# A two-layer mixer and expert trunk: key sums one block later, key root ahead, modulation chunks spread over all levels, four lead chunks on TensorE, column sums in three parts

## The diff under test

The sum of the key block b (`kk_sum`) is given to PE after the projection block 9+b instead of 8+b, and DVE takes its result one block later, the last one at the start of `rwkv_inputs`. ACT takes the square root for the keys ahead of the evacuations of `g`; the block `gate_r` 1 moves ahead of the `vres` and `a` blocks on PE and ACT. The 16 modulation steps of `back_work` are dealt 2, 3, 3, 3, 3, 2 instead of 0, 0, 2, 5, 5, 4. PE takes 4 lead chunks instead of 6, DVE 12 instead of 10, the order of the lead DMAs follows, and the two copies of the turned input go from DVE to ACT. The 24 one-column sums of the modulation of a layer's second half are done in three parts of eight, behind the two state products and at the old place, in banks 3 and 4 instead of a turn of the two shared banks.

```diff
--- before.py
+++ after.py
@@ -40,15 +40,16 @@
 VR = slice(64, 80)
 N_RAW = 2
 LEVELS = 6
+MOD_PARTS = ((3, 0, 8), (4, 8, 16), (4, 16, 24))
 ADA_PC, ADA_Z = (12, 8), (0, 2, 4, 6)
 ADA_OUT = 9
 BACK_TAPS = (4, 8, 6, 0, 0, 0)
-BACK_ADA = (0, 0, 2, 5, 5, 4)
+BACK_ADA = (2, 3, 3, 3, 3, 2)
 DECAY = float(np.exp(-0.5))
 PAD_P, PAD_C = 16, CONV_K - 1
 MIX_FILLS = 16
-ADA_LEAD, LEAD_PE = 16, 6
-LEAD_DMAS = ((6, 2), (0, 2), (8, 1), (2, 2), (9, 1), (10, 1), (4, 2), (11, 1), (12, 1), (13, 1), (14, 1), (15, 1))
+ADA_LEAD, LEAD_PE = 16, 4
+LEAD_DMAS = ((4, 2), (6, 2), (0, 2), (8, 1), (9, 1), (2, 2), (10, 1), (11, 1), (12, 1), (13, 1), (14, 1), (15, 1))
 
 
 C_ID, C_ONES, C_BONES, C_TRI_S, C_TRI_I = (P * i for i in range(5))
@@ -283,18 +284,18 @@
         def za_blocks(l):
 
             run = lambda name, first, n: [(l, name, b) for b in range(first, first + n)]
-            order = run("pc", 0, 6) + run("z", 0, NB_RKV + 1 + l) + run("gate_r", 0, 1)
-            order += run("vres", 0, 4 * l) + run("a", 0, 4) + run("g", 0, 4) + run("gate_r", 1, 3)
+            order = run("pc", 0, 6) + run("z", 0, NB_RKV + 1 + l) + run("gate_r", 0, 2)
+            order += run("vres", 0, 4 * l) + run("a", 0, 4) + run("g", 0, 4) + run("gate_r", 2, 2)
             order += run("gate_p", 0, 4) + run("tok_a", 0, 2)
             order += run("gate_p", 4, 2) + run("tok_v", 0, 2)
             order += run("gate_p", 6, 2) + run("akv", 0, 2) + run("mean_c", 0, 1)
             order += run("gate_r", 4, 2) + run("var_c", 0, 1) + run("gate_r", 6, 2)
-            order += run("gate_c", 0, 2) + run("mods", 0, 1) + run("gate_c", 2, KC - 2)
+            order += run("gate_c", 0, KC)
             return order
 
         ZA = {key: n for n, key in enumerate(za_blocks(0) + za_blocks(1))}
         Z_ORDER = list(ZA)
-        BY_DVE, BY_BOTH = ("mean_c", "var_c", "mods"), ("gate_p", "gate_c")
+        BY_DVE, BY_BOTH = ("mean_c", "var_c"), ("gate_p", "gate_c")
         ACT_DONE, DVE_DONE = {}, {}
         for key in ZA:
             if key[1] not in BY_DVE:
@@ -700,6 +701,10 @@
 
             def mixer(l):
                 if l == 0:
+                    for t in range(NT):
+                        act.wait_ge(xt_ps, t + 1)
+                        src = ps_t[:, 1024 * t:1024 * (t + 1)].rearrange("p (k n) -> p k n", n=P)
+                        act.activation(xT[:, :, P * t:P * t + P], src, ACT.Identity).then_inc(x_ready, KC // NT)
                     act.wait_ge(x_ready, KC)
                     act.activation(h_t[:, :], x_t[:, :], ACT.Square, scale=1.0 / 32).then_inc(xsq_ready, KC)
                     root(rstd[:, :])
@@ -734,13 +739,14 @@
                 gate(l, "gate_r", 0)
                 act.wait_ge(sigt_ps, l + 1)
                 act.activation(scr[:, 6144:7168], ps_t[:, 5 * 512:7 * 512], ACT.Sigmoid).then_inc(sigt_ready, 1)
+                gate(l, "gate_r", 1)
                 for b in range(4 * l):
                     evac((l, "vres", b), bon[:, b, :], ACT.Sigmoid, bias=pcol(l, "v0", b))
                 for b in range(4):
                     evac((l, "a", b), a_b[:, b, :], ACT.Sigmoid, bias=pcol(l, "a0", b))
+                root(inv4_t)
                 for b in range(4):
                     evac((l, "g", b), gg[:, b, :])
-                root(inv4_t)
 
                 act.wait_ge(cum_ps, l + 1)
                 act.wait_ge(zd_ready, ZD[l, "kk"] + 4)
@@ -749,7 +755,6 @@
                 act.activation(scr[:, 1024:2048], ps_t[:, 4 * 512:6 * 512], ACT.Exp, scale=DECAY).then_inc(decay_ready, 1)
                 act.wait_ge(decay_used, l + 1)
                 act.activation(scr[:, 0:1024], ps_t[:, 4 * 512:6 * 512], ACT.Exp, scale=-DECAY).then_inc(decay_ready, 1)
-                gate(l, "gate_r", 1)
                 gate(l, "gate_r", 2)
 
                 act.wait_ge(pool_ps, l + 1)
@@ -1019,10 +1024,7 @@
                         chunk, used = ada_ring[:, n % 3, :], ada_free
                     if k == 0 or n == LEAD_PE:
                         if li > 0:
-                            if li == 2:
-                                dve.wait_ge(za_ready, ZA[0, "mods", 0] + 1)
-                            else:
-                                dve.wait_ge(mod_ps, (0 if li == 1 else 2) + (1 if t < 2 else 2))
+                            dve.wait_ge(mod_ps, (0, 1 if t < 2 else 2, 3, 4 if t < 2 else 5)[li])
                         ins = dve.tensor_scalar(acc, chunk, c_silu[:, k:k + 1], None, ALU.mult)
                     else:
                         dve.wait_ge(*((lead_used, n - LEAD_PE) if lead else (ada_free, 3 + n - ADA_LEAD)))
@@ -1044,15 +1046,14 @@
                 c0, c1 = ((0, 16), (16, 24), (0, 24))[2 if part is None else part]
                 o = l * P_W + P_OFF["ada_b"] + 24 * i
                 if li % 2 == 0:
-                    dve.wait_ge(mod_ps, li + part + 1)
+                    dve.wait_ge(mod_ps, (1, 4)[l] + part)
                     bk = 6 if (li, part) == (2, 1) else 7
                     ins = dve.tensor_tensor(mods[:, li, c0:c1], bank(bk, 24)[:, c0:c1], par[:, o + c0:o + c1], ALU.add)
                 else:
-                    dve.wait_ge(za_ready, ZA[l, "mods", 0] + 1)
-                    dve.tensor_tensor(mods[:, li, :], bank(ZA[l, "mods", 0] % 2, 24), par[:, o:o + 24], ALU.add
-                                      ).then_inc(zy_done, 1)
-                    released((l, "mods", 0))
-                    dve.wait_ge(zy_done, zy[0])
+                    dve.wait_ge(mod_ps, (3, 6)[l])
+                    for bk, a, b in MOD_PARTS:
+                        ins = dve.tensor_tensor(mods[:, li, a:b], bank(bk)[:, SEQ + a:SEQ + b], par[:, o + a:o + b], ALU.add)
+                    link(ins)
                     o = l * P_W + P_OFF["norm_g"] + 8 * i
                     dve.scalar_tensor_tensor(out=gain[:, li, :], in0=mods[:, li, 8:16], scalar=1.0,
                                              in1=par[:, o:o + 8], op0=ALU.add, op1=ALU.mult).then_inc(mods_ready, 1)
@@ -1097,6 +1098,9 @@
                 norm_scale(li, gain[:, li, :], hs_ready)
                 if li == 2:
                     finish_mods(2, 1)
+
+            def key_norm(b):
+                dve.tensor_scalar(inv4[:, b, :], take(), 1e-24, None, ALU.max).then_inc(zd_free, 1)
 
             def mix_shift(l):
 
@@ -1124,12 +1128,13 @@
                             link(dve.tensor_copy(v_first[:, :], v))
                         else:
                             link(dve.tensor_tensor(v_first[:, :], v_first[:, :], v, ALU.subtract))
-                    if 9 <= b < 13:
-                        dve.tensor_scalar(inv4[:, b - 9, :], take(), 1e-24, None, ALU.max).then_inc(zd_free, 1)
+                    if 10 <= b < 13:
+                        key_norm(b - 10)
                     if l == 0 and b == 9:
                         finish_mods(0, 1)
 
             def rwkv_inputs(l):
+                key_norm(3)
                 dve.wait_ge(zd_free, zd[0])
                 inverse(inv4_t, None)
                 for b in range(4):
@@ -1480,12 +1485,7 @@
             dve.wait_ge(c_sig_ready, 1)
             dve.tensor_tensor(c_silu[:, :], c_sig[:, :], par[:, P_C:P_C + KC], ALU.mult).then_inc(c_silu_ready, 1)
             dve.wait_ge(c_silu_ready, 1)
-            ada_steps(1)
-            for t in range(NT):
-                dve.wait_ge(xt_ps, t + 1)
-                src = ps_t[:, 1024 * t:1024 * (t + 1)].rearrange("p (k n) -> p k n", n=P)
-                dve.tensor_copy(xT[:, :, P * t:P * t + P], src).then_inc(x_ready, KC // NT)
-            ada_steps(3)
+            ada_steps(KC - LEAD_PE + 2)
             norm_root(0)
             ada_steps(KC - 2)
             finish_mods(0, 0)
@@ -1729,11 +1729,11 @@
                 for k in range(KC):
                     mean_tile(li, k)
 
-            def mod_columns(li, c0, c1, bk):
+            def mod_columns(li, c0, c1, bk, at=0):
 
                 pe.wait_ge(ada_free, 3 + 24 * li + KC * c1 // 8 - ADA_LEAD)
                 for c in range(c0, c1):
-                    last = mm(bank(bk, 24)[:, c:c + 1], ada_acc[:, P * c:P * c + P], cc(C_ONES, 1))
+                    last = mm(bank(bk)[:, at + c:at + c + 1], ada_acc[:, P * c:P * c + P], cc(C_ONES, 1))
                 return last
 
             def mod_sums(li, part=None):
@@ -1773,8 +1773,8 @@
                     w = fill_at(n, P * n_blocks, 0, KC)
                     for b in range(n_blocks):
                         give_za((l, name, at + b), z_parts(w, P * b))
-                        if name == "z" and 8 <= at + b < 12:
-                            kk_sum(l, at + b - 8)
+                        if name == "z" and 9 <= at + b < 13:
+                            kk_sum(l, at + b - 9)
                     at += n_blocks
 
             def kk_sum(l, b):
@@ -2057,6 +2057,10 @@
                             for s in range(2):
                                 out_more(s, g, hf, b, tok_of(vt_, s, g, hf, b), of(rk_t, s, g, hf, b))
 
+                def mod_part(i):
```

(7 more changed lines are left out.)

## The program it belongs to

```python
def _ada(x, c, w, b, g):                      # w: (1024, 3072)
    mod = jax.nn.silu(c) @ w + b
    shift, scale, gate = jnp.split(mod, 3, axis=-1)
    h = _rms(x, g) * (1 + scale[:, None, :]) + shift[:, None, :]
    return h, gate[:, None, :]
...
    kk = hd(k * k_scale)
    kk = kk / jnp.maximum(jnp.sqrt(jnp.sum(kk * kk, axis=-1, keepdims=True)), 1e-12)
    kh = hd(k * (1 + (a - 1) * k_a))
    o = _wkv7_scan(rh, hd(decay), kh, vh, kk, hd(a))
...
for l in range(DEPTH):
    h, gate = _ada(x, c, ada_w[l, 0], ada_b[l, 0], norm_g[l, 0])
    z = h @ w_cat
    ...
    x = x + gate * (merged @ w_o[l])
    h, gate = _ada(x, c, ada_w[l, 1], ada_b[l, 1], norm_g[l, 1])
    y = _swiglu(...) if l % 2 == 0 else _moe(...)
    x = x + gate * y
```

## Baseline

| | before |
| --- | --- |
| time, median of 3 runs | 1991.92 us (1991.11 to 1998.88) |
| profiled execution, own time | 1989.71 us |
| its span | 1987.9 us |
| mean granted PE clock | 0.963 |
| PE busy | 1867.2 us (94%) |
| DVE busy | 1447.8 us (73%) |
| ACT busy | 961.6 us (48%) |
| POOL busy | 103.0 us (5%) |

### One profiled run, no edit

One profiled execution on the slowest core, in us unless ns is written; L12 is line 12 of the kernel. 1 busy time (PEld: TensorE's weight loads), 2 busy tenths in 40 slices (PEclk: granted clock), 3 DMA queues, 4 the chain that ended last, 5 costly groups with the idle time before them and its releaser, 6 DMA issues.

```text
span 1987.9 us, 29379 instructions
## 1 busy us (share of the span) xinstructions
PE 1867.2 (94%) x11566; PEld 1551.2 (78%) x11574; DVE 1447.8 (73%) x1386; ACT 961.6 (48%) x847; POOL 103.0 (5%) x148
## 2 busy tenths in 40 slices
PE   7889987899999889899799999999999999999997
PEld 5767876778878678788688888888888888878886
DVE  5665645665545555643799998999989999899996
ACT  2122211154432131211577777777777777667774
POOL 0401201100003001100000000000000000000000
PEclk8999988999999989899799999999999999999999
DMA  9632334775535312513599998999989999889993
GB/s 381 227 149 86 127 138 166 255 238 180 185 128 199 139 43 81 187 43 127 200 363 366 372 370 298 362 369 368 370 300 362 374 358 375 307 327 360 371 370 130
DMA packets 220746, 504.59 MB, mean 254 GB/s; under 512 B 9904, under 2 KB 36784, under 8 KB 220544
## 3 DMA queue, kind: packets, MB, share of 16 engines
q1 hardware_dynamic: 208480, 460.65, 63.7%
q0 software_dynamic: 12192, 42.86, 6.3%
HBM read 502.43 MB, written 1.05 MB: 253 GB/s over the span
## 4 chain that ended last, share of the span: by engine, by line
PE 81%; DVE 8%; DMA 5%; issue 3%; ACT 3%; POOL 0%; DVEq 0%; SPq 0%; ACTq 0%
PE ps L1675 25%; PE ps L2088 18%; PE ps L2090 17%; PE ps L2089 17%; DMA wide<-in_ada_w 4%; DVE w_lo L1391 2%; DVE wide L1029 1%; PE ps L2104 1%; PE ps L2269 1%; ACT w_hi L843 1%; DMA gate_r<-in_x 0%; DVE h L1083 0%; DVE rstd L1004 0%; PE ps L2120 0%; DVE merged L1646 0%
## 5 line engine op out<-in xcount | busy, mean ns | idle before, releaser
L1391 DVE TENSOR_TENSOR w_lo<-ring,w_hi 128x2048 fp32r<-128x2048 f32 x369 | 840.0, 2290 | 146.3 <-ACT w_hi L843 145.6
L843 ACT ACTIVATE w_hi<-ring 128x2048 fp32r<-128x2048 f32 x369 | 707.6, 1919 | 322.7 <-PE ps L2090 322.7
L2088 PE MATMUL ps<-w_hi,f_hi 128*128 128x512 f32 x1072 | 427.1, 398 | 9.4 <-DVE w_lo L1391 3.9
L2090 PE MATMUL ps<-w_hi,f_lo 128*128 128x512 f32 x1072 | 420.4, 392 | 0.0
L2089 PE MATMUL ps<-w_lo,f_hi 128*128 128x512 f32 x1072 | 419.7, 392 | 0.0
L1675 PE MATMUL ps<-h,ring 128*128 128x256 f32 x1392 | 326.6, 393 | 12.4 <-ACT raw L680 6.6
L1675 PEld LDWEIGHTS ps<-h,ring 128*128 128x128 f32 x1392 | 269.3, 196 | 56.8 <-issue 12.5
L2088 PEld LDWEIGHTS ps<-w_hi,f_hi 128*128 128x128 f32 x1072 | 202.8, 189 | 52.9 <-issue 9.4
L2090 PEld LDWEIGHTS ps<-w_hi,f_lo 128*128 128x128 f32 x1072 | 202.4, 189 | 43.9
L2089 PEld LDWEIGHTS ps<-w_lo,f_hi 128*128 128x128 f32 x1072 | 202.8, 189 | 40.7
L2088 PE MATMUL ps<-w_hi,act_hi 128*128 128x512 f32 x536 | 214.3, 400 | 8.7 <-DVE act_lo L1407 7.9
(11 more groups left out here) (294 smaller groups left out, 1533.3 us busy)
## 6 DMA issues: line engine op xcount, KB each, us to landing
ring<-in_moe_w SPq DMA_DIRECT2D x336, 1024.0 KB, 7.1
ring<-in_w_in SPq DMA_DIRECT2D x20, 2048.0 KB, 9.3
wide<-in_ada_w POOLq DMA_DIRECT2D x80, 512.0 KB, 5.0
ring<-in_ffn_w SPq DMA_DIRECT2D x66, 512.0 KB, 4.5
ring<-in_w_o SPq DMA_DIRECT2D x4, 2048.0 KB, 12.0
scr<-in_ada_w SPq DMA_DIRECT2D x4, 1024.0 KB, 11.1
ring<-in_rwkv_proj SPq DMA_DIRECT2D x2, 2048.0 KB, 8.9
scr<-in_ada_w SPq DMA_DIRECT2D x4, 512.0 KB, 13.4
```

The lines of the kernel that those rows point to most:

```text
L843: act.activation(w_hi[:, slot % N_SPLIT, :], pieces[:, slot, :], ACT.Identity).then_inc(hi_ready, 1)
L1391: dve.tensor_tensor(w_lo[:, slot % N_SPLIT, :], pieces[:, slot, :], w_hi[:, slot % N_SPLIT, :].bitcast(f32), ALU.subtract).then_inc(split_ ...
L2088: pe.matmul(dst, lh, rh, start=first, stop=False, skip_group_check=True)
L2090: return pe.matmul(dst, ll, rh, start=False, stop=last, skip_group_check=True)
```

## On the chip

Faster: a run takes 1.3% less time than it did.

The kernel after takes 1967.13 us (median of 4 runs, 1961.10 to 1968.62) against 1991.51 us before (4 runs). The ratio is 0.9873 with a 95% interval of 0.9829 to 0.9917: faster by 1.3%, about 24 us, where 13 us were predicted.

The account below looks back on a forecast made before the run. The prediction took PE to bound the mixers as well as the experts and aimed at its waits. Its terms, 9 - 1 + 5.9 + 1 = 14.9 us, were kept as 13, for 1979 us, between 1969 and 1990.

Parts of the forecast that it names:

- The recurrence: Last inversion levels, both layers: fewer modulation steps remove most of PE's waits for the g product copies, 9 of 10.9 us.
- The early levels: First two stages of the recurrence: five steps per layer, 6.4 us of DVE, move into some slack; charged 1 us.
- The rival in the prediction: First levels: DVE falls behind, stalling PE at each update in both layers; about 1998 us, slower given 0.06.
- The key sums one block later: Key sums: PE's waits of 3.4 and 2.5 us for the squares go, 5.9 us.
- The key root and the gate block earlier: Root and gate_r 1: the moved block fills a shorter wait but pushes g evacuations and exponential back; counted 0.
- Four lead chunks on PE instead of six: Lead: two chunks fewer save 3.5 us, later chunks 0 and 1 cost about 1.5 us; counted 1 us.
- The column sums in three parts: Modulation column sums: splitting them fills no wait that the profile rows show; counted 0.
- The cut from 14.9 to 13 us: Whole kernel: of the summed gain of 14.9 us the prediction kept 13, for 1979 us.

## Review

### Why the change gave twice what was predicted

The kernel got 24 us faster where 13 us were predicted. The main cause is the spreading of the modulation steps over all six stages of the recurrence (one ahead of the five inversion levels and one in each). With only that done the kernel took 1974.4 us against 1989.2 us, a ratio of 0.9912 (0.9888 to 0.9936). With everything but that done the ratio was 0.9962, against 0.9873 for the whole change. The spreading is worth 14 to 18 us of the 24, by medians and by ratios. The prediction named it as the largest term but sized it at half.

- **The recurrence, predicted 8 us (9 us of waits, less 1 us for the early levels), measured 15 us.** This is the step that failed. The prediction took only the two long waits of PE for DVE's copies of the g product, 7.4 us in layer 0 and 3.5 us in layer 1, and cut these 10.9 us down to 9. With the spreading alone, PE's idle time in the recurrence of both layers fell from 18.3 to 7.8 us, by 10.5 us; with the other parts in place the same edit took it from 20.3 to 8.1 us, by 12.2 us. The long waits went, and so did four small ones of the same chain (0.3 to 0.9 us each, for the convolution norm and the level updates), while stops with no visible cause grew. The cause behind them all is in DVE's program: before, it stood 13.4 us in layer 0 and 12.6 us in layer 1 for chunks that had not landed, in four waits each; with the steps spread it never did. So waits and early levels together were worth 10.5 to 12.2 us in the traces, not 8.
- **What is left of the 15 us is not located.** The prediction had no term for the clock, and in the trace with the spreading alone PE's busy time in the recurrence was 5.7 us lower on the same instructions; eight transposes of layer 1, for instance, took 1.09 us instead of 1.97 us. This is not shown to be an effect of the spreading. The kernel with all parts but the spreading had the lowest busy time of all, 195.5 us, against 198.4 us with the spreading; in the kernel after, the same eight transposes took 1.96 us with no wait ahead of them; and in the experts, where the change touches nothing, PE was busy for 1007.8 us after, for 1010.7 us before and for 1014.2 us with the spreading alone. The Trainium skill, page "TensorE: Matmul & The Clock Gate", section "Part 1: The HAM clock gate", says that the engine's normal state is the slow one and that activity releases it. The traces agree in that they show two levels, 1.97 and 1.09 us for the same work.
- **The early levels, charged with 1 us, measured nothing.** The rival in the prediction, that DVE with eight convolution taps and three steps in a level stalls PE, did not come about. The first level took 24.58 us before and 24.46 us after, the second and third 16.56 and 16.57 us before and 16.57 and 16.59 us after. The second and third before, and then after:

```profile
190.63:207.19 16.56, 16.00 (x243) 14.11 (x241) 12.76 (x22) 3.15 (x6) 2.68 (x2) 1.00 0.35 129
207.19:223.76 16.57, 16.01 (x245) 13.89 (x243) 10.92 (x20) 3.15 (x6) 3.64 (x4) 1.00 0.21 65
```

```profile
185.94:202.51 16.57, 16.02 (x243) 14.12 (x241) 14.67 (x25) 3.15 (x6) 4.16 (x5) 1.00 0.61 208
202.51:219.10 16.59, 16.03 (x246) 13.90 (x245) 12.55 (x21) 3.17 (x7) 4.15 (x5) 1.00 0.34 113
```

  DVE is busy for 14.67 of 16.57 us in the fuller one (the third busy column), so it still fits, with little to spare. The three steps of that level ran in one piece, 4.06 us, on chunks that had landed.
- **Relieving the last level alone is not enough.** With two steps moved out of the last level only, both long waits (7.4 and 3.5 us) vanished and the kernel gained 7.9 us, a ratio of 0.9960 (0.9939 to 0.9980). PE's idle time in the recurrence fell by 5.4 us, half of what the whole spreading gives. The levels with five steps on three ring buffers were still late: DVE waited 9.7 us for chunks in layer 0.
- **The key sums one block later, predicted 5.9 us, measured 6.2 us alone** (ratio 0.9968, 0.9952 to 0.9983). Right: the waits for the squares of the keys were bubbles in a stretch bound by PE, and the waits behind them in that stretch stayed as long as they were.
- **The key root and the gate block earlier, predicted 0, measured 0 alone** (0.9998, 0.9983 to 1.0012). Right in its mechanism: a block of 3.7 us that filled the time ahead of a wait went to fill an earlier one, and the later wait grew from 3.5 to 4.7 us in each layer.
- **Four lead chunks on PE instead of six, predicted 1 us, measured 0 alone** (1.0001, 0.9989 to 1.0013), which does not exclude 1 us. The late landing of chunks 0 and 1 was foreseen at 1.5 us and was 1.5 us. The products behind it took 1.9 us longer than before, which was not foreseen; without any wait there, they took 3.60 us in one trace and 4.27 us in another.
- **The column sums in three parts, predicted 0.** They were not run alone. The product of the four ratios of the parts alone is 0.9879 against 0.9873 for the whole. That leaves about 1 us for them, but the intervals would hide several us either way.
- **The cut from 14.9 to 13 us** had no row behind it and went the wrong way.

Two things stay open. One is the part of the spreading's gain beyond the 10.5 to 12.2 us of idle time. The other is why PE stops for about 2 us at some places where the profile shows no wait. Such stops appear in layer 0 when the longer wait nearby goes, and in layer 1 at the same place in every kernel, with the wait and without.

### What to carry to other kernels

When work of an engine with slack stands between others' steps, give each stage no more of it than its ring of buffers holds ready, here three chunks. Stages with four and five steps turned chunks on their way into waits of DVE, and these into waits of the bounding engine. Count all waits of that chain, the small ones too. Compare idle time and busy time apart, and in more than one trace: PE's busy time on the same instructions moved by several us with the clock, and one trace made it look like an effect of the change. Moving a filler block from one wait to another on the same chain gained nothing that could be measured.

### What the runs showed of the hardware

The length of the last idle time does not tell which clock TensorE gets behind it. In layer 1 before, 61 small matmuls behind a stop of 2.15 us took 2.00 us, about half speed:

```profile
828.43 0.74 PE L1675 MATMUL ps<-rkv,scr 64*64 64x64 f32 x18 [2.15 <-issue]
```

With the lead alone changed the stop was longer, with waits of 1.1 and 0.4 us ahead of it where there were 0.9 and 0.4 us before, and the same matmuls ran at full speed:

```profile
828.10 0.39 PE L1674 MATMUL ps<-rkv,scr 64*64 64x64 f32 x10 [2.34 <-issue]
...
828.34 1.15 PE L1674 MATMUL ps<-rkv 64*64 64x64 f32 x61
```

Near the start of that kernel a wait of 1.47 us, behind only 3.65 us of work, was followed by eight matmuls in 5.50 us that took 3.60 us before. Behind waits of 2.8 us and more for DVE's copies, the eight transposes took 1.97 us in both layers of all five kernels that have these waits; without such a wait they took between 1.09 and 1.96 us. What else decides was not found.
